# Rows of the split x at 288 elements, and no short products ahead of the first panel of k

## What was changed

x_hi and x_lo each had rows of 320 elements, of which the last 288 were used; now rows have just 288. The three products of 64 columns ahead of panel 6 are taken out. Nothing else is changed.

```diff
     XW = HALO + OWN
-
-    XROW = 2 * HALO + OWN
...
-        x_hi, x_lo = (sb(name, [P, KD, XROW], F32R)[:, :, XROW - XW:XROW] for name in ("x_hi", "x_lo"))
+        x_hi = sb("x_hi", [P, KD, XW], F32R)
+        x_lo = sb("x_lo", [P, KD, XW], F32R)
...
                     for split in mem_split:
                         pe.wait_ge(split, 1)
-
-                    for _ in range(3):
-                        pe.matmul(PS[:, 0, 0:P // 2], ones[:, 0:P], ones[:, 0:P // 2], start=True, stop=True)
```

## What the kernel has to compute

```python
h = x @ w_in + b_in                       # (2048,1024) x (1024,5632)
c_a, c_glu, c_gate, g_u, g_v, g_gate, xq, x_gate = split(h)
y_conv = silu(ln(causal_conv31(c_a * sigmoid(c_glu))))
y_gmlp = gelu(g_u) * (tril(ws) @ ln(gelu(g_v)) + bs)        # per head, per 128 positions
k, v   = split(mem @ w_kv + b_kv)                           # 256 memory rows
y_xatt = softmax(xq @ k.T * 128**-0.5) @ v                  # 4 heads
y = concat(y_conv * silu(c_gate), y_gmlp * silu(g_gate), y_xatt * silu(x_gate))
x = ln(2**0.25 * x + y @ w_out + b_out)
```

## Baseline

| | before |
|---|---|
| median of 3 runs | 222.06 us (221.79 to 224.43) |
| the profiled execution | 221.36 us, span 219.6 us |
| spans of the 8 cores | 216.7 to 219.6 us |
| TensorE busy | 211.1 us (96%) |
| VectorE, ScalarE, GpSimd busy | 170.6, 113.7, 138.6 us |
| granted TensorE clock, by core | 0.990 to 0.996 |

### Its profile

How to read it: one execution, slowest core, us unless ns; L and a number is a source line. 1 busy time by engine, 2 the same in 40 slices (tenths; PEclk the granted TensorE clock), 3 DMA queues, 4 the chain that set the end, 5 groups by cost and what they waited for, 6 DMA issues and landing times.

```text
span 219.6 us, 3960 instructions; the slowest of 8 cores (216.7 to 219.6 us)
## 1 busy us (share of the span) xinstructions
PE 211.1 (96%) x1590; PEld 202.9 (92%) x1590; DVE 170.6 (78%) x331; ACT 113.7 (52%) x149; POOL 138.6 (63%) x81
## 2 busy tenths in 40 slices
PE   7999999999999999999999999999999999999980
PEld 7999899999999999999999999999999888888870
DVE  1684669999999964997999999992994695405675
ACT  5564853835446639868363387456454367331010
POOL 2664724699929899179667129999878906280131
PEclk9999999999999999999999999999999999999996
DMA  5999999957685558854296650545554545400022
GB/s 156 273 324 262 366 324 305 345 181 245 212 243 146 194 192 245 330 192 161 98 346 258 194 191 3 191 191 191 204 185 191 191 191 194 175 16 0 0 97 96
DMA packets 8354, 43.38 MB, mean 198 GB/s; under 512 B 912, under 2 KB 1040, under 8 KB 4240
## 3 DMA queue, kind: packets, MB, share of 16 engines
q1 hardware_dynamic: 8336, 43.13, 58.3%
HBM read 42.08 MB, written 1.05 MB: 196 GB/s over the span
## 4 chain that ended last, share of the span: by engine, by line
PE 76%; DMA 12%; SPq 4%; POOL 3%; ACT 1%; DVE 1%; issue 1%; DVEq 0%; ACTq 0%
PE banks L426 54%; DMA w_stage<-in_weights 12%; PE banks L585 7%; PE banks L587 7%; PE banks L586 7%; POOL w_split L802 3%; SPq L374 3%; ACT w_split L642 1%; PE banks L543 1%; PE banks L567 1%; DVE residual L1160 0%; DVE residual L1153 0%; DVEq L154 0%; SPq L378 0%; SPq L392 0%
## 5 line engine op out<-in xcount | busy, mean ns | idle before, releaser
L802 POOL TENSOR_TENSOR w_split<-w_stage,w_split 128x1024 fp32r<-128x1024 f32 (+1 forms) x46 | 107.6, 2364 | 29.8 <-ACT w_split L642 29.6
L426 PE MATMUL banks<-x_hi,w_split 128*128 128x256 f32 (+1 forms) x448 | 79.5, 279 | 0.0
L642 ACT CAST w_split<-w_stage 128x2048 fp32r<-128x2048 f32 (+1 forms) x33 | 59.6, 1808 | 28.1 <-PE banks L587 11.8
L953 DVE SCALAR_TENSOR_TENSOR banks<-conv_in,columns,banks 128x256 f32<-128x256 f32 x174 | 70.6, 481 | 0.0
L426 PEld LDWEIGHTS banks<-x_hi,w_split 128*128 128x128 f32 x448 | 68.9, 188 | 0.0
L426 PE MATMUL banks<-x_lo,w_split 128*128 128x256 f32 (+1 forms) x224 | 62.5, 279 | 0.0
L426 PEld LDWEIGHTS banks<-x_lo,w_split 128*128 128x128 f32 x224 | 42.1, 188 | 0.0
L897 DVE TENSOR_TENSOR w_split<-w_stage,w_split 128x2048 fp32r<-128x2048 f32 x8 | 19.4, 2422 | 15.6 <-ACT w_split L642 15.6
L585 PE MATMUL banks<-w_split,y_split 128*128 128x512 f32 (+1 forms) x70 | 26.4, 377 | 0.0
L587 PE MATMUL banks<-w_split,y_split 128*128 128x512 f32 (+1 forms) x70 | 26.1, 373 | 0.0
L586 PE MATMUL banks<-w_split,y_split 128*128 128x512 f32 (+1 forms) x70 | 25.9, 370 | 0.0
(11 more groups left out here) (118 smaller groups left out, 318.0 us busy)
## 6 DMA issues: line engine op xcount, KB each, us to landing
w_stage<-in_weights SPq DMA_DIRECT2D x29, 1024.0 KB, 6.1
w_stage<-in_weights SPq DMA_DIRECT2D x4, 512.0 KB, 14.2
start_stage<-in_start SPq DMA_DIRECT2D x6, 272.0 KB, 6.5
start_stage<-in_start SPq DMA_DIRECT2D x6, 256.0 KB, 7.0
out_rows<-in_out_rows SPq DMA_DIRECT2D x1, 1536.0 KB, 11.1
mem_stage<-in_mem SPq DMA_DIRECT2D x1, 1024.0 KB, 22.9
y_t<-in_bias_rows SPq DMA_DIRECT2D x1, 1024.0 KB, 12.6
residual<-in_x_rows SPq DMA_DIRECT2D x1, 1024.0 KB, 9.1
```

What stands on the lines that cost most here:

```text
L426: m = pe.matmul(dst, w, v, start=(n == 0), stop=(n == len(terms) - 1))
L642: act.copy(whl[:, j % WR, 0, e], wstage[:, j % WR, e]).then_inc(w_hi, 1)
L802: pool.tensor_tensor(whl[:, j % WR, 1, e], wstage[:, j % WR, e], whl[:, j % WR, 0, e].bitcast(F32), ALU.subtract).then_inc(w_lo_pool, 1)
L953: dve.scalar_tensor_tensor(c_norm[:, g, :] if k == TAPS - 1 else acc[g % 2], src, w, acc[g % 2], ALU.mult, ALU.add).then_inc(tap_done, 1)
```

## Forecast, written ahead of the run

The prediction took TensorE to bound the kernel from about 46 to 206 us. It summed 222.06 - 0.0 (short products) + 0 (rows of x) = 222 us and predicted 222.1 us, with 220.4 to 225.4 us holding 8 times in 10.

## Measured

The edit cost 0.61% of the run time.

The kernel takes 223.49 us (median of 20 runs, 222.4 to 224.38) where the one before takes 222.55 us (median of 20 runs). The ratio is worked out from undisturbed runs alone and so says more than the two medians, which lie 0.94 us apart: 1.0061, 95% interval 1.0043 to 1.0078. The kernel is slower by about 1.4 us (0.61% of 222.55 us), a small but certain loss.

What follows compares the result with a forecast made beforehand.

Steps and rivals of the forecast that it cites:

- 0.5 us either way: Products that read x_hi and x_lo: moving their rows nets 0 us, with perhaps 0.5 us faster or slower.
- The pitch of a row costs nothing: Products streaming x: row pitch falls from 1280 to 1152 bytes, with no cost to win or lose, net 0 us.
- Strongest way to the other side: 416 + 208 products streaming x: rows off the former grid cost 8 ns each, 5.0 us; slower by over 2%: chance 0.15.
- The three short products can go at no gain and no loss: Before the first panel of k: start about 0.25 us sooner, then wait 0.25 us longer for GpSimd; net 0.0 us.

## Looking back

### Why the prediction was right in its range and wrong in its reasons

The main cause of the loss: TensorE streams a row of x more slowly when the row lies 128 bytes off its former place. With rows of 288 elements every second row does. (The panels are 48 products each, in the order k, q, x_gate, mem_v, v, u and the gates; k and mem_v multiply the memory rows, the others x.) Where x is streamed as 256 columns, one product follows another after 116.7 ns instead of 113.3, and 480 products in a row take 56.07 us instead of 54.97. With the rows alone shortened the kernel took 222.66 us, 1.0037 of before (1.0003 to 1.007). With rows of 320 and every row displaced by 128 bytes, the pace was 117.8 ns and the kernel took 1.0086 of before (1.004 to 1.0132). The second, smaller cause is the missing short products, told below.

- *The forecast was no change: 222.1 us, 220.4 to 225.4.* The time is 223.49 us, in the range, and the ratio of 1.0061 is inside 2%. The sum behind it was zero, and the real sum for a core is not: +2.6 us from panel 3 (the second a panel) to the output projection, on a core that had run k to mem_v at the quick pace. That the time fell into the range is luck as far as the reasons go: 0.5 us either way was allowed for the rows, and they cost such a core 1.8 us.
- *The pitch of a row costs nothing, since products from x and from the memory rows take the same 278 and 283 ns.* This step failed. A product's own duration includes the time in which it overlaps its neighbours; it grew by 2 ns, from 278 to 280. The distance between starts grew by 3.4 ns. The comparison was poor for another reason too: it came from the one core that ran k to mem_v at the slow pace, so products at unlike paces looked alike. The chain of waits had the clue: a string of 448 products took 53.27 us, 118.9 ns each (with a few waits and longer products in it), and a later one of 480 took 54.97 us, 114.5 ns each, with TensorE busy in both.
- *Strongest way to the other side: 8 ns more for each product that streams x.* The mechanism named there, rows off their former grid, is the one that acts. The size was wrong: 3.4 ns with half of the rows displaced, 4.5 ns (117.8 less 113.3) with all.
- *What was not thought of: v gains.* In v the rows of x are the stationary operand. Its panels took 5.47 to 5.56 us in place of 5.66 to 5.74, 0.55 us less in all three together: its products settled at 113 ns and not 118. That is not simply the place of the rows, since with every row displaced two of its panels stayed at 118 ns and one was quick on four cores of eight. The 286-column panels lose about 0.2 us in all.
- *The three short products can go at no gain and no loss, because the panel of k then waits for GpSimd.* This step failed too. After the change no core waited for GpSimd there; all eight ran that panel's 48 products in 5.65 us. With the short products alone left out four cores of eight did wait, and a core that did not, at the quick pace, took 140.5 us from panel 3 to the output projection where such cores had taken 140.8 or 140.9. So the saving can be had, but the products did something else, which no term of the sum held: behind them the panels from k to mem_v mostly ran at 113 ns. With them, and rows of 288, all eight cores did so; without them, and rows of 288, none did. With rows of 320 it was seven of eight cores from q on with them, and four of eight without. At the slow pace 48 products take 5.65 us for 5.44. On rows of 288 the loss is 143.5 less 142.7 us, 0.8 us a core net of the saving. Taking the short products out alone gave 1.0021 of before (0.9984 to 1.0058), which by itself could be nothing.
- *Sum.* In the traces a core at the quick pace took 140.9 us from panel 3 to the output projection; rows of 288 add 1.8 us (142.7), the missing short products 0.8 us (143.5). The kernel lost only about 1.4 us, because its time is that of the slowest core and the cores of before lay further apart: in the traced execution one of them already ran k to mem_v at the slow pace and took 143.0 us. The spans of all recorded executions (whole program, medians in us) show it as well, with smaller losses for the core in the middle than in the traces:

| | executions | median core | slowest core |
|---|---|---|---|
| before | 23 | 218.9 | 220.3 |
| short products left out | 12 | 219.3 | 220.8 |
| rows of 288 | 12 | 220.2 | 220.9 |
| both (after) | 20 | 220.6 | 221.7 |

The first three rows are from one chip; the last is from the comparison of the two kernels, perhaps on another.

What stays open: why a displaced row slows the stream, what in the short products leads to the quick pace, and why a stream at one of the two paces holds it for some 45 us. The runs show that it does, at which places and by how much, not the machinery. No run tried other displacements than 128 bytes, and each kernel was traced with all cores at the full clock in one execution only.

### What to carry to other kernels

Where TensorE is the bound, read the distance between the starts of products (the number of products in a window, or a long piece of the chain divided by its count), not the duration of one, and do it on several cores: 113 and 118 ns looked the same in the column of means. An unused pad in a row or a few idle-looking products may hold a stream of products at its quicker pace; before taking them out, run each alone. And look at the granted clock first: at 0.81 these differences could not be seen here, and the comparison had to be made again at the full clock.

### What the runs showed of the hardware that was not expected

- In the panels from k to mem_v, products of 256 columns with a weight load each go at one of two steady paces, 113.3 or 117.8 ns from start to start, at a granted clock of 1.00, where no row is displaced. The same program with the same addresses ran at one on some cores and at the other on others (before: seven and one; without the short products: four and four), and kept it through eight panels and two small stages, unless a wait for GpSimd in the first of them changed it (three cores).
- The Trainium skill's page "TensorE: Matmul & The Clock Gate" gives, in the section "Back-to-back issue gap", N / 2.4 + 2.5 ns for an isolated gap at the full clock, an estimate of 109 ns for 256 columns, and says that in pairs of weight load and product the spacing is set by both. Our traces show 113.3 or 117.8 ns, more than the formula; the measurement decides.
- A row of 256 columns streamed from a place 128 bytes off, on a grid of 256 bytes, costs 4.5 ns at the full clock, from its first product on, and nothing that can be seen where the mean granted clock was 0.81: there the panels that stream x ran at 133 ns in all kernels.
